# Reordering the projection and the mixing stage and rewriting the head of the last stage of a hybrid decoder layer

## The edit

Projection: the steps that multiply the keys by a (`la_mul`) and free a bank of squares (`kss_max`) move into the middle of the next wide tile; the four narrow query tiles stand together ahead of the key logarithms; the key normalisation (`key_norm`) stands behind the first value tile; the sums of squares of the attention keys are spread over the value tiles. Mixing: the prompt's attention gets smaller weights, so that its steps stand earlier and closer; GpSimd folds the norm's gain and bias into `g` and `bonus`; the wait for the stores at the end of the stage becomes a wait of ScalarE in the last stage. Last stage: mean and variance stand ahead of the stream's splits on VectorE; the root and reciprocal of the variance become ScalarE's Ln and Exp; x is turned without its norm, and the norm's factor is applied to gate and hidden values instead; ScalarE splits up to 5 units ahead instead of 4.

```diff
@@ -757,19 +757,21 @@
     out += wide(FK0) + [("lw", 1), ("la", 1), ("kss", 0), ("key_mix", 3), ("lw_scan", 0)]
+    each = lambda kind, *ns: [(kind, n) for n in ns]
     for f in range(3):
         later = [("lw", f + 2), ("la", f + 2)] if f + 2 < FT else []
-        out += wide(FK0 + 1 + f) + later + [("kss", f + 1), ("la_mul", f), ("kss_max", f), ("lw_scan", f + 1)]
-    each = lambda kind, *ns: [(kind, n) for n in ns]
-    out += wide(FF0) + [("la_mul", 3), ("kss_max", 3), ("fox_square", 0)]
-    out += nar(FQ0, FQ0 + 1) + each("kss_log", *range(FT)) + each("kss_exp", *range(FT)) + each("key_norm", 0, 1)
-    out += nar(FQ0 + 2, FQ0 + 3) + [("query_square", None), ("forget", 0)]
-    out += wide(FV0) + [("forget_exp", None), ("forget_log", None), ("fss", 0), ("fox_square", 1), ("fss", 1), ("fox_square", 2)]
-    out += each("fss_exp", 0, 1) + each("key_norm", 2, 3)
-    out += wide(FV0 + 1) + [("fss", 2), ("fox_square", 3), ("qss", None), ("fss", 3)] + each("fss_exp", 2, 3) + [("qss_exp", None)]
-    out += each("fss_mul", 0, 1) + [("forget", 1)]
-    out += wide(FV0 + 2) + each("fss_mul", 2, 3) + [("query", None), ("mids", None)]
-    out += wide(FV0 + 3) + [("past", None), ("mids_exp", None)]
+        w = wide(FK0 + 1 + f)
+        out += w[:2] + [("la_mul", f), ("kss_max", f)] + w[2:] + later + [("kss", f + 1), ("lw_scan", f + 1)]
+    w = wide(FF0)
+    out += w[:2] + [("la_mul", 3), ("kss_max", 3)] + w[2:] + [("fox_square", 0)]
+    out += nar(*range(FQ0, FQ0 + FT)) + [("query_square", None), ("forget", 0)]
+    out += each("kss_log", *range(FT)) + each("kss_exp", *range(FT))
+    out += wide(FV0) + [("forget_exp", None), ("forget_log", None)] + each("key_norm", 0, 1) + [("fss", 0), ("fox_square", 1)]
+    w = wide(FV0 + 1)
+    out += w[:2] + [("fss", 1), ("fox_square", 2)] + each("fss_exp", 0, 1) + each("key_norm", 2, 3) + w[2:]
+    out += [("fss", 2), ("fox_square", 3), ("qss", None)]
+    out += wide(FV0 + 2) + [("fss", 3)] + each("fss_exp", 2, 3) + [("qss_exp", None)] + each("fss_mul", 0, 1) + [("forget", 1)]
+    out += wide(FV0 + 3) + each("fss_mul", 2, 3) + [("query", None), ("mids", None), ("past", None), ("mids_exp", None)]
     out += nar(*range(R0, R0 + FT)) + nar(LG0) + [("own_mix", None)]
@@ -1433,6 +1435,7 @@
+        act.wait_ge(self.zeroed, 1)
         act.wait_ge(self.x_turned, 1)
@@ -1718,8 +1721,8 @@
     for f in range(FT):
-        fox += [("fp_vt", f, 1.0), ("fp_scores", f, 2.0), ("fp_exp", f, 1.0), ("fp_normalise", f, 1.0), ("fp_turn", f, 1.0),
-                ("fp_values", f, 1.5)]
+        fox += [("fp_vt", f, 0.3), ("fp_scores", f, 1.5), ("fp_exp", f, 1.2), ("fp_normalise", f, 1.2), ("fp_turn", f, 0.5),
+                ("fp_values", f, 0.3)]
     fox += [("fp_out", None, 0.5), ("fs_in", None, 0.5), ("fs_new", None, 1.0), ("fs_scores", 0, 0.1)]
@@ -1734,7 +1737,7 @@
-def mix(sems, nc, B, a, o, prefetch, store, spill, gate_slots):
+def mix(sems, nc, B, C, a, o, prefetch, store, spill, gate_slots):
@@ -1747,7 +1750,7 @@
         gates = Gates(sems, nc, B, bank[1], gate_slots)
-        order = mix_order()
+        order, p_link = mix_order(), sem("p_link")
         block = ctx.enter_context(nc.Block())
@@ -1775,10 +1778,18 @@
             store(sp, o["state_prompt"], rw.s_out[:])
-            store.wait(sp)
...
         def _(pool):
+            link = Chain(pool, p_link)
+            g, bonus, par = B["g"], B["bonus"], C["par"]
+            for f in range(FT):
+                last = nc.gpsimd.tensor_scalar(bonus[:, f], bonus[:, f], par("lnb", f), None, ALU.add)
+            link(last)
+            link(nc.gpsimd.tensor_tensor(bonus, bonus, g, ALU.mult))
+            for f in range(FT):
+                last = nc.gpsimd.tensor_scalar(g[:, f], g[:, f], par("lnw", f), None, ALU.mult)
+            link(last)
             nc.gpsimd.memset(fs.q[:], 0.0).then_inc(fs.zeroed, 1)
@@ -1989,7 +2000,7 @@
-    steps = [("mean", 0, 0), ("o", 2, 2), ("var", 0, 0), ("o", 3, 2)]
+    steps = [("mean", 0, 0), ("var", 0, 0), ("o", 2, 2), ("o", 3, 2)]
     steps += [("o", n, 2) for n in range(2)] + [("merged_t", n, 0) for n in range(2)] + [("out", n, 4) for n in range(2)]
@@ -2020,6 +2031,7 @@
     steps, loads = plan
+    state_stored = store.n
     with ExitStack() as ctx:
@@ -2033,14 +2045,14 @@
         gates, prod, merged = B["gates"], sb("prod", [NAR, 2, 512]), sb("merged", [NAR, 2, 512])
-        x1, xn, junk = sb("x1", [NAR, 2, 512]), sb("xn", [NAR, 2, 512]), sb("junk", [NAR, 512])
+        x1, junk = sb("x1", [NAR, 2, 512]), sb("junk", [NAR, 512])
         sums, rstd, scaled = sb("sums", [NAR, 3]), sb("rstd", [NAR, 1]), sb("scaled", [P, 2, FT, NAR])
...
         y_high, merges, merged_high, merged_split = sem("y_high"), sem("merges"), sem("merged_high"), sem("merged_split")
-        x_squared, x_summed, x_rooted, normed = sem("x_squared"), sem("x_summed"), sem("x_rooted"), sem("normed")
+        x_squared, x_summed, x_rooted, x_inverted = sem("x_squared"), sem("x_summed"), sem("x_rooted"), sem("x_inverted")
         hn_scaled, hn_high, hn_split = sem("hn_scaled"), sem("hn_high"), sem("hn_split")
@@ -2067,11 +2079,11 @@
-        def walk(split_units):
+        def walk(split_units, depth):
...
             for name, n, units in steps:
-                upto = (units[-1] + 1 if units else at_of[name, n]) + LOW_DEPTH - 1
+                upto = (units[-1] + 1 if units else at_of[name, n]) + depth - 1
                 while at < min(upto, stream.n):
@@ -2097,20 +2109,17 @@
             nc.vector.tensor_tensor(yb_s[1][:], yb, yb_s[0][:].bitcast(F32), ALU.subtract).then_inc(yb_done, 1)
-            for name, n in walk(lambda i: stream.split("dve", dve, nc.vector, i)):
-                if name == "mean":
-
-                    done(dve, name, n)
-                    read(nc.vector.scalar_tensor_tensor(y, spread(psum(name, n), FT), -1.0 / DH, y, ALU.mult, ALU.add), name, n)
+            done(dve, "mean", 0)
+            read(nc.vector.scalar_tensor_tensor(y, spread(psum("mean", 0), FT), -1.0 / DH, y, ALU.mult, ALU.add), "mean", 0)
+            was_read(dve, "mean", 0)
+            nc.vector.tensor_tensor(sq[:], y, y, ALU.mult).then_inc(squared, 1)
+            dve.wait_ge(squared, 1)
+            link(nc.vector.tensor_tensor(y, y, B["g"], ALU.mult))
+            for name, n in walk(lambda i: stream.split("dve", dve, nc.vector, i), LOW_DEPTH):
                 if name == "var":
                     dve.wait_ge(rooted, 1)
-                    link(nc.vector.reciprocal(root[:], root[:]))
                     link(nc.vector.tensor_tensor(y, y, root[:], ALU.mult))
-                    for f in range(FT):
-                        last = nc.vector.tensor_scalar(y[:, f], y[:, f], par("lnw", f), par("lnb", f), ALU.mult, ALU.add)
-                    link(last)
                     link(nc.vector.tensor_tensor(y, y, B["bonus"], ALU.add))
-                    link(nc.vector.tensor_tensor(y, y, B["g"], ALU.mult))
                     link(nc.vector.tensor_copy(y_s[0][:], y))
@@ -2132,14 +2141,6 @@
                     read(nc.vector.tensor_copy(x1[:, n], psum(name, n)[0:NAR]), name, n)
-                    if n == 1:
-                        dve.wait_ge(x_squared, 2)
-                        nc.vector.tensor_tensor(sums[:, 2:3], sums[:, 0:1], sums[:, 1:2], ALU.add).then_inc(x_summed, 1)
-                        dve.wait_ge(x_rooted, 1)
-                        link(nc.vector.reciprocal(rstd[:], rstd[:]))
-                        for half in range(2):
-                            was_read(dve, "out", half)
-                            nc.vector.tensor_scalar(xn[:, half], x1[:, half], rstd[:], None, ALU.mult).then_inc(normed, 1)
                 if name == "hn_t":
@@ -2147,11 +2148,19 @@
                     nc.vector.tensor_tensor(hn_s[1][:, c], scaled[:, n], hn_s[0][:, c].bitcast(F32), ALU.subtract).then_inc(hn_split, 1)
+                    if n == 1:
+                        dve.wait_ge(x_squared, 2)
+                        nc.vector.tensor_tensor(sums[:, 2:3], sums[:, 0:1], sums[:, 1:2], ALU.add).then_inc(x_summed, 1)
                 if name == "up":
+                    if n == 0:
+                        dve.wait_ge(x_rooted, 1)
+                        nc.vector.reciprocal(rstd[:], rstd[:]).then_inc(x_inverted, 1)
+                        dve.wait_ge(x_inverted, 1)
                     dve.wait_ge(gated, n + 1)
...
                         done(dve, "hid_t", n - 2)
-                    read(nc.vector.tensor_tensor(hid[:, n % 2], psum(name, n)[0:NAR, 256:512], gate[:, n % 2], ALU.mult), name, n)
+                    read(nc.vector.scalar_tensor_tensor(hid[:, n % 2], psum(name, n)[0:NAR, 256:512], rstd[:], gate[:, n % 2],
+                                                        ALU.mult, ALU.mult), name, n)
             for half in range(2):
@@ -2159,16 +2168,15 @@
             psum = lambda *step: bank[group[step][0]]
-            for name, n in walk(lambda i: stream.split("act", act, nc.scalar, i)):
```

(29 more changed lines are left out.)

## The computation

```python
def layer(x, prev_shift, S0, past, lw):
    x = x + 0.5 * swiglu_ffn(x, ffn1_norm, ffn1_wg, ffn1_wu, ffn1_wd)
    h = rms_norm(x, mix_norm)
    p = h @ w_in
    ...
    y_a, new_shift, new_S = rwkv7_branch(p_a, ...)
    q = rms_norm(q.reshape(B, T, N_HEADS_B, HEAD_DIM), fox_q_norm)
    k = rms_norm(k.reshape(B, T, N_HEADS_B, HEAD_DIM), fox_k_norm)
    logf = jax.nn.log_sigmoid(f_logit.astype(jnp.float32) + fox_b_f.astype(jnp.float32))
    y_b = fox_prompt(q, k, v, logf) if past is None else fox_sample(q, k, v, logf, pk, pv, plogf)
    merged = jax.nn.sigmoid(g_a) * (y_a @ w_o_a) + jax.nn.sigmoid(g_b) * (y_b @ w_o_b)
    x = x + merged @ w_out
    x = x + 0.5 * swiglu_ffn(x, ffn2_norm, ffn2_wg, ffn2_wu, ffn2_wd)

# the end of rwkv7_branch, on the recurrence's output y:
    mean = jnp.mean(y, axis=-1, keepdims=True)
    var = jnp.mean(jnp.square(y - mean), axis=-1, keepdims=True)
    y = (y - mean) * lax.rsqrt(var + LNX_EPS) * lnx_w + lnx_b
    y = y + jnp.sum(r * k * r_k, axis=-1, keepdims=True) * v
    y = y.reshape(B, T, D_A) * g
```

## Where the time went without the edit

| | |
|---|---|
| median of 3 runs | 944.35 us (941.62 to 944.81) |
| profiled execution, its own time | 941.73 us |
| its span (slowest core, 3) | 939.9 us, mean granted clock 0.907 |
| spans of the 8 cores | 897.8 to 939.9 us |
| TensorE matmul busy | 839.3 us (89%) |
| VectorE busy | 530.5 us (56%) |
| ScalarE busy | 257.6 us (27%) |
| GpSimd busy | 51.1 us (5%) |
| HBM read | 113.54 MB, 122 GB/s over the span |

### One profiled run, no edit

The page is one execution under the profiler, slowest core; times in us unless marked ns, Lnnn a source line. Parts: engine busy times, 40 slices in busy tenths (PEclk is TensorE's granted clock), DMA queues, the critical chain, the costliest instruction groups (busy, mean ns, idle before and its releaser), DMA issues. The chain is left out here.

```text
span 939.9 us, 15178 instructions; the slowest of 8 cores (897.8 to 939.9 us)
## 1 busy us (share of the span) xinstructions
PE 839.3 (89%) x6494; PEld 727.6 (77%) x6494; DVE 530.5 (56%) x820; ACT 257.6 (27%) x390; POOL 51.1 (5%) x58
## 2 busy tenths in 40 slices
PE   3999999999999999978886996889669987779998
PEld 3999999999999999978885895769425654446664
DVE  5555544555445555737555484531694324868986
ACT  4311100111001112212115412543432102547784
POOL 0000000000000000080000002000050031000000
PEclk9999999999999999998997997855577788789999
DMA  8233252222322222331114122000083245969992
GB/s 266 73 94 98 82 182 90 91 85 79 107 93 89 92 85 94 102 119 56 61 30 137 37 81 63 1 1 1 22 313 94 77 154 169 380 206 307 333 370 100
DMA packets 34795, 115.39 MB, mean 123 GB/s; under 512 B 5912, under 2 KB 6680, under 8 KB 34728
## 3 DMA queue, kind: packets, MB, share of 16 engines
q1 hardware_dynamic: 31512, 104.95, 33.8%
q0 software_dynamic: 3072, 9.44, 3.2%
q10 hardware_dynamic: 144, 0.04, 0.0%
HBM read 113.54 MB, written 0.87 MB: 122 GB/s over the span
## 5 line engine op out<-in xcount | busy, mean ns | idle before, releaser
L242 PE MATMUL ring<-f_nh,wide_hi_f 128*128 128x260 f32 x992 | 288.2, 291 | 27.2 <-DVE wide_lo_f L230 23.0
L244 PE MATMUL ring<-f_nh,wide_lo_f 128*128 128x260 f32 x992 | 285.5, 288 | 2.3 <-issue 2.3
L243 PE MATMUL ring<-f_nl,wide_hi_f 128*128 128x260 f32 x992 | 285.0, 287 | 2.7 <-issue 2.7
L242 PEld LDWEIGHTS ring<-f_nh,wide_hi_f 128*128 128x128 f32 x992 | 192.5, 194 | 28.7 <-issue 20.0
L244 PEld LDWEIGHTS ring<-f_nh,wide_lo_f 128*128 128x128 f32 x992 | 192.3, 194 | 3.6 <-issue 3.6
L243 PEld LDWEIGHTS ring<-f_nl,wide_hi_f 128*128 128x128 f32 x992 | 192.5, 194 | 2.3 <-issue 2.0
L230 DVE TENSOR_TENSOR wide_lo_f<-wide_raw,wide_hi_f 128x1024 fp32r<-128x1024 f32 (+1 forms) x86 | 103.2, 1200 | 3.0
L242 PE MATMUL ring<-f_hh,wide_hi_f 128*128 128x260 f32 x352 | 99.5, 283 | 0.0
L244 PE MATMUL ring<-f_hh,wide_lo_f 128*128 128x260 f32 x352 | 99.4, 282 | 0.0
L243 PE MATMUL ring<-f_hl,wide_hi_f 128*128 128x260 f32 x352 | 99.3, 282 | 0.0
L228 DVE CAST wide_hi_f<-wide_raw 128x1024 fp32r<-128x1024 f32 (+1 forms) x86 | 58.0, 674 | 24.3 <-DMA wide_raw<-in_up 8.6
(11 more groups left out here) (358 smaller groups left out, 1171.7 us busy)
## 6 DMA issues: line engine op xcount, KB each, us to landing
wide_raw<-in_up SPq DMA_DIRECT2D x44, 512.0 KB, 3.7
stream_raw<-in_up SPq DMA_DIRECT2D x34, 512.0 KB, 8.0
wide_raw<-in_w_in SPq DMA_DIRECT2D x27, 512.0 KB, 3.5
stream_raw_early<-in_w_gate SPq DMA_DIRECT2D x16, 512.0 KB
wide_raw<-in_down SPq DMA_DIRECT2D x16, 448.0 KB, 3.3
stream_raw_early<-in_down SPq DMA_DIRECT2D x11, 512.0 KB, 5.9
stream_raw<-in_down SPq DMA_DIRECT2D x11, 512.0 KB, 10.0
stream_raw_early<-in_up SPq DMA_DIRECT2D x10, 512.0 KB, 10.0
```

Source lines behind the costliest of these rows:

```text
L242: self.nc.tensor.matmul(out, wh, hi[:, k, c], start=k == 0, stop=False)
L243: self.nc.tensor.matmul(out, wh, lo[:, k, c], start=False, stop=False)
L244: return self.nc.tensor.matmul(out, wl, hi[:, k, c], start=False, stop=k == kn - 1)
```

## Forecast, written ahead of the run

The prediction took TensorE to bound both stages before the tail, and the tail, except in three stretches. Gains of 13 + 4 + 2 + 4 + 2 = 25 us off 944.35 gave about 919 us, range 905 to 932.

## Timing with the edit

Change in run time: -4.1%.

The changed kernel takes 904.73 us (median of 4 runs, 903.59 to 906.33) against 944.58 us for the kernel before beside it: ratio 0.9593, 95% interval 0.9555 to 0.9632. The forecast was 919 us; the time lies at the lower end of its range (905 us once rounded), and the gain is 40 us where 25 were forecast. The profiled execution took 903.59 us; its slowest core is core 1 with a span of 901.8 us.

A forecast was written before the change was run, and what follows sets the result against it.

The forecast's parts named there:

- a gain of 13 forecast: Projection: the new order moves two TensorE waits out of its way and returns some clock; together 13 us.
- waits for split weights: Projection: TensorE waits once 7.4 us for split weights, prepared by VectorE only after the key normalisation; the new order removes it.
- for a bank (5.9): Projection: TensorE waits 5.9 us for VectorE to free a bank; the new order removes it.
- 2 for the clock: Projection, after the long wait: clock averages 0.87 over 30 us, about 4 us lost; half should return.
- new waits: Projection: the reordered sums of squares may bring new waits of 1 to 2 us.
- a gain of 4 forecast: Mixing: gate and key products fill TensorE's room in the substitutions, but as much work enters TensorE-bound rounds; 4 us net.
- the strongest danger: Mixing: GpSimd's nine new instructions delay zeroing for the prompt's queries; denser attention adds waits; about 952 us; slower given 0.04.
- The 8 us for each of four attention passes: Mixing, the slower case: in-order TensorE waits for ScalarE and VectorE some 8 us a pass, spending the gain.
- a gain of 6 forecast: Last stage without the store wait: 4 us for its start plus 2 for the normalisation of x.
- the head: Start of last stage: reciprocal and scalings leave the path, first steps stop queueing behind splits, one more table load: 4 us.
- the normalisation of x: Last stage: normalising x ahead of the transposes (0.88 us and its root) goes: 2 us.
- The dropped wait for the stores: Before the last stage: VectorE idles 3.19 us before its first instruction; the store wait is about 2 of it.

## Looking back

### Why the forecast of 919 us had the right direction and was 14 us too high

The changed kernel gained 40 us (944.6 to 904.7). The main cause is the projection's new order: its stage fell from 144.0 to 123.9 us on the mean core, and with that order alone in the kernel before it fell to 124.3 and no other stage moved by more than 0.6. The second is the weave of the prompt's attention, which acts on the slowest core only: alone in the kernel before it left the mean of the eight spans where it was (917.3 against 916.0 us) and took the longest from 939.9 to 928.5, and the time to 926.3 to 930.3 us from 937.1 to 942.3 beside it (ratio 0.9880, interval 0.9825 to 0.9935). What it is worth inside the changed kernel is not shown: with the old weave put back there, the time was 905.5 to 908.6 us against 903.6 to 906.3. The last stage gave 5.5 us and the barrier 1.4 on the mean core; neither was tried alone.

The accounts close on two levels. On the mean core: -20.1 projection, -4.1 rounds, +0.8 substitutions, +5.9 chain, -1.4 barrier, -5.5 last stage and -0.5 ahead of it make -24.9. On the slowest core of each profiled execution: -20.3 projection, -13.9 rounds, +0.3 substitutions, +3.2 chain, -1.4 barrier, -5.2 last stage and -0.8 ahead of it make -38.1. The second account compares core 3 of one execution with core 1 of another, so the 13.9 us of its rounds hold the luck of the draw told below.

**Projection, a gain of 13 forecast, 20 measured: right mechanism, mis-sized.** The forecast took the waits for split weights (7.4 us) and for a bank (5.9), added 2 for the clock and took 1 to 2 off for new waits. The waits went as forecast: TensorE's idle time fell by 14.1 us. The clock was the mistake, the term that was mis-sized: 2 us forecast, 6.0 measured. TensorE's busy time for the same matmuls fell by that much, since the granted clock rose from 0.94 to 0.99 (2.4 GHz nearly throughout). The forecast looked at one stretch of 30 us behind one wait, which began when more than half of that wait's half-clock time was over (499 to 509 us on core 3; the stretch read was 505 to 535), and gave back half of its loss. Two shorter waits had 3.4 us at the half clock behind them as well, one of 2.9 us for a bank and one of 2.2 at the sums of squares; the first wait for a bank had none. With only the two bank steps moved, 5.9 us of waits taken away shortened the stage by 8.5. New waits did not come; of the two at the sums of squares, 3.6 us in all, one of 2.0 was left.

**Mixing, a gain of 4 forecast; measured a loss of 2.6 on the mean core and a gain of 10.4 on the slowest: the step that failed.** The forecast was that gate and key products would fill TensorE's room beside the substitutions and that the stage would shorten by it. The room was filled: TensorE was busy 21.4 of 30.8 us there instead of 18.0 of 30.0, at a clock of 0.77 instead of 0.56. But the chain behind, which had lost that work, grew from 90.6 to 96.5 us. The larger part is one wait at its head, for ScalarE's unpacking of the inverse: it went from 0.7 to 5.9 us on the mean core, and TensorE's idle time in the chain from 9.4 to 13.3 us. It goes with the weave: 5.4 us with the new weave alone in the kernel before, 1.1 with the old one put back into the changed kernel. The rest is the clock, which fell from 0.87 to 0.75: TensorE's busy time rose by 1.9 us with less work. The chain is not bounded by the amount of TensorE's work: with four of the 16 gate units moved back behind the substitutions it took 94.8 us at 0.82 and the whole kernel 901.6, though that wait grew to 9.1 us; which steps had filled it in the kernel before stays open. Moving work out of the chain gained nothing.

What the mixing stage did give, the forecast had not seen, because it reasoned on one core; that it forecast a gain here and the slowest core had one is luck. With the old weave the rounds took anything from 70.8 to 86.5 us on cores that run the same program in the same execution, and the clock was the difference: after one wait of 2 us TensorE ran at the half clock for 10 us on one core and for 44 us on another, busy all along. Each of the four profiled kernels with the old weave had one to three cores with rounds at the long end. Such a core sets the time where it is already late: it did in the kernel before (86.5 us on core 3) and not with the projection's order alone (86.5 us on cores 4 and 6, which begin the projection 13 us ahead of core 1, the longest). The new weave, which also does away with that wait, makes all eight cores take 72.5 to 73.0 us. That the weave narrows the spread is shown, by the run with it alone (68.2 to 69.8 us) and by the changed kernel without it (79.9 to 90.5); that this one wait is what does it is read from the timeline (all eight cores of the kernel before fall to the half clock behind it; with the weave alone only one does at that place, for 3 us) and was not tried by itself. The forecast's own profile had the hint: spans from 897.8 to 939.9 us on equal work, and a clock of 0.907 on the longest.

The Trainium skill, page TensorE: Matmul & The Clock Gate, Part 1 (The HAM clock gate), says that the array is throttled by default and that activity releases it. The return after 10 us agrees. The 44 us at half clock with TensorE busy throughout by the profile go against it, and here the measurement decides; what held that core back stays open, and no run here was aimed at it.

**GpSimd's instructions ahead of the zeroing, named as the strongest danger: real, but small.** They take 6.4 us and raise TensorE's wait for the prompt's queries to 7.0 to 7.5 us; with the zeroing ahead of them it was 2.9 to 3.4, the rounds 4.0 us shorter and the time 901.4 us (900.6 to 904.2), a difference from 904.7 that the ratios do not separate. The 8 us for each of four attention passes that would have cost the gain did not come: it is one wait, once.

**Last stage, a gain of 6 forecast, 5.5 measured: right in sum, by pieces that were off.** Of the 6, 4 were for the head and 2 for the normalisation of x. The RWKV output is ready 8.8 us after VectorE's start instead of 14.1. Half of that is given back by the time that the first merged tile is split (13.4 us on from there instead of 10.9), since VectorE, busy 13.2 of the 13.4, still has the same units to split. So the head gave 2.7. Turning x without its norm gave 2.8, and the first hidden values lost 1.5: ScalarE loads the gate's table (1.28 us) only once the reciprocal is there, and VectorE waits 1.95 us for the gate. The rest of the 5.5, about 1.5, lies behind and is not accounted for. The dropped wait for the stores gave 1.4 where 2 were forecast.

On ScalarE's table loads the Trainium skill, page ScalarE: Activation LUTs, section What ACT_TABLE_LOAD costs, gives about 1283 ns for one; the trace shows 1.28 us. The Trainium skill, same page, section Table sets: the hidden batching unit, has the logarithm and the exponential served by one load. In this kernel each of the two brings a load of its own (at 764.58 and 766.39 us in core 1 of the changed kernel), and the measurement decides: the pair costs 2.6 us of loads where the square root cost one.

### What to carry to other kernels

Where a program runs alike on all cores and the metric is the slowest, read the spans and the stage lengths of all cores first: a stage whose length differs by 16 us at equal work can be worth more than its mean says. Price a wait of TensorE by its length plus what the half clock costs in and behind it; here 5.9 us of waits were worth 8.5, and 14 were worth 20. Before moving work from one stretch to fill another, ask whether its old place was bounded by that work: here it was not. With the new order a wait of some 6 us opened at the head of the chain, and the clock fell.

### What was not expected of the hardware

- Two cores with the same instructions and the same wait stayed at the half clock for 10 and for 44 us. In the kernel before the rounds' lengths fall on a few values: 70.8, near 76 and 86.5 us at clocks of 0.76, 0.69 to 0.75 and 0.64. With the projection's order alone 72.3 and 82.8 stand beside these.
- The busy share says little of such a stretch: 44.4 of 44.4 us busy at the clock 0.50. With the new weave TensorE idled more in the rounds (10.7 us instead of 7.9 on the mean core, both without GpSimd's arithmetic) and they were still 8.0 us shorter, at 0.86 instead of 0.71.
- Adding work to the chain (four gate units in the list of steps, some 2.4 by their time) raised its clock from 0.75 to 0.82 and did not lengthen it.
- Four GpSimd instructions on 128x72 values took 2.3 us (adding a bias) and 3.1 us (scaling by a gain); four on VectorE that do both took 1.00 us in the kernel before.
